# Low parts and sums of the first weight blocks of an up projection: VectorE in place of GpSimd

**Profiler page.** One profiled execution on the slowest core, in us unless ns is written; L12 is line 12 of the kernel. 1 busy time (PEld: TensorE's weight loads), 2 busy tenths in 40 slices (PEclk: granted clock), 3 DMA queues, 4 the chain that ended last, 5 costly groups with the idle time before them and its releaser, 6 DMA issues.

```text
span 1498.2 us, 25230 instructions
## 1 busy us (share of the span) xinstructions
PE 1408.5 (94%) x8844; PEld 1239.4 (83%) x8844; DVE 1016.6 (68%) x1689; ACT 719.1 (48%) x1217; POOL 198.7 (13%) x190
## 2 busy tenths in 40 slices
PE   7999988987999999999999999989789999999996
PEld 6888766676999999878798888768689999998784
DVE  3654165399999998544731777784899999984546
ACT  3222177436766667333223534461467676663231
POOL 0012110043222220000100100020432222200000
PEclk9999999998999999999988999999999999999998
DMA  5334342686877785543412211361577787752221
GB/s 191 104 106 146 91 131 76 207 174 134 163 156 169 162 163 167 211 152 138 148 47 85 63 61 62 103 226 43 139 148 158 169 164 154 171 175 100 84 70 63
DMA packets 229892, 197.67 MB, mean 132 GB/s; under 512 B 16914, under 2 KB 196930, under 8 KB 229394
## 3 DMA queue, kind: packets, MB, share of 16 engines
q1 hardware_dynamic: 179578, 161.33, 35.0%
q0 software_dynamic: 50240, 35.33, 14.7%
HBM read 180.08 MB, written 26.63 MB: 138 GB/s over the span
## 4 chain that ended last, share of the span: by engine, by line
PE 81%; DVE 10%; ACT 4%; issue 3%; DMA 1%; POOL 1%; SPq 0%; DVEq 0%; ACTq 0%; POOLq 0%
PE ps L890 36%; PE ps L1177 30%; PE ps L901 5%; PE ps L871 3%; PE ps L1329 2%; ACT w_hi L1478 1%; PE ps L965 1%; PE ps L999 1%; DVE x_reg L2196 1%; DVE w_lo L1980 1%; DVE x_reg L2200 1%; ACT attn_side L1462 1%; PE ps L1223 1%; DMA out_gla_p<-arena 1%; DVE x_reg L2178 1%
## 5 line engine op out<-in xcount | busy, mean ns | idle before, releaser
L890 PE MATMUL ps<-w_hi,xh_reg 128*128 128x512 f32 x768 | 308.0, 401 | 4.6 <-DVE x_reg L2178 2.5
L890 PE MATMUL ps<-w_hi,xl_reg 128*128 128x512 f32 x768 | 301.7, 393 | 0.0
L890 PE MATMUL ps<-w_lo,xh_reg 128*128 128x512 f32 x768 | 301.7, 393 | 0.0
L1980 DVE TENSOR_TENSOR w_lo<-raw,w_hi 128x2048 fp32r<-128x2048 f32 (+1 forms) x53 | 116.0, 2188 | 245.0 <-ACT w_hi L1478 245.0
L1177 PE MATMUL ps<-xh_reg,w_hi 128*128 128x288 f32 x704 | 211.9, 301 | 2.5 <-DVE arena L2308 2.3
L1177 PE MATMUL ps<-xl_reg,w_hi 128*128 128x288 f32 x704 | 207.3, 295 | 0.0
L1177 PE MATMUL ps<-xh_reg,w_lo 128*128 128x288 f32 x704 | 207.3, 294 | 0.0
L1478 ACT ACTIVATE w_hi<-raw 128x2048 fp32r<-128x2048 f32 (+1 forms) x55 | 100.9, 1834 | 218.8 <-PE ps L901 203.3
L890 PEld LDWEIGHTS ps<-w_hi,xh_reg 128*128 128x128 f32 x768 | 145.9, 190 | 36.6 <-issue 3.3
L890 PEld LDWEIGHTS ps<-w_hi,xl_reg 128*128 128x128 f32 x768 | 145.6, 190 | 31.3
L890 PEld LDWEIGHTS ps<-w_lo,xh_reg 128*128 128x128 f32 x768 | 145.9, 190 | 28.5
(11 more groups left out here) (243 smaller groups left out, 2580.8 us busy)
## 6 DMA issues: line engine op xcount, KB each, us to landing
raw<-in_ffn_w_up SPq DMA_DIRECT2D x132, 256.0 KB, 3.9
arena<-in_ffn_w_up SPq DMA_DIRECT2D x88, 256.0 KB, 3.4
raw<-in_ffn_w_down SPq DMA_DIRECT2D x40, 512.0 KB, 4.5
raw<-in_attn_w_in SPq DMA_DIRECT2D x24, 512.0 KB, 4.7
raw<-in_gla_w_in SPq DMA_DIRECT2D x24, 512.0 KB, 4.6
raw<-in_ffn_w_up POOLq DMA_DIRECT2D x44, 256.0 KB, 5.5
arena<-in_ffn_w_up POOLq DMA_DIRECT2D x44, 256.0 KB, 5.7
out_swa_s<-in_state_swa_kv SPq DMA_DIRECT2D x16, 496.0 KB, 6.5
```

The source lines that it names most:

```text
L890: mm = pe.matmul(out, lhs(i, a), rhs(i, b), start=first and i == 0 and a + b == 0, stop=last and i == ks - 1 and a == 1)
L1980: dve.tensor_tensor(w_lo[:, n % 2, 0:a], raw[:, n % 2, 0:a], w_hi[:, n % 2, 0:a].bitcast(F32), ALU.subtract).then_inc(lo_done, 1)
```

**Starting point.**

| what | value |
|---|---|
| time, median of 3 runs | 1498.1 us (1497.78 to 1498.28) |
| profiled execution: its own time, its span | 1499.95 us, 1498.2 us |
| busy: TensorE (PE), VectorE (DVE), ScalarE (ACT), GpSimd (POOL) | 1408.5, 1016.6, 719.1, 198.7 us |
| chain that ended last | PE 81%, DVE 10%, ACT 4%, issue 3% |
| VectorE, low part of a 128x1024 group in the loop (L2281) | 1.22 us each |
| VectorE, sum of two 128x512 blocks in the loop (L2290, L2296) | 0.68 us each |
| VectorE, low parts of the last rows of the features (L2205 at 354.19 us, two) | 1.01 us |
| VectorE, T3, T4 and low part of T1, 128x1152 (L2377, L2379, L2205) | 1.35 us each |
| ScalarE, a 128x1152 and a 128x1024 high part (L1606, L1635) | 1.15 us, 1.05 us |
| ScalarE, copy of a product (L1689) | 0.41 us |

**Task.**

```python
def conv_ffn(x, buf, w_up, conv_w, conv_b, w_down):
    T = x.shape[1]
    u = x @ w_up
    ext = jnp.concatenate([buf.astype(u.dtype), u], axis=1)
    y = conv_b + sum(conv_w[j] * ext[:, j:j + T] for j in range(CONV_W))
    val, gate = y[..., :D_FF], y[..., D_FF:]
    return (jax.nn.silu(gate) * val) @ w_down, ext[:, -(CONV_W - 1):]
...
        xp = layer_norm(DN_ALPHA * xp + mp, ln_mix_g[l], ln_mix_b[l])
        xs = layer_norm(DN_ALPHA * xs + ms, ln_mix_g[l], ln_mix_b[l])
        ...
        fp, cbp = conv_ffn(xp, buf0, ffn_w_up[l], ffn_conv_w[l], ffn_conv_b[l], ffn_w_down[l])
        fs, cbs = conv_ffn(xs, state_ffn_conv[l], ffn_w_up[l], ffn_conv_w[l], ffn_conv_b[l], ffn_w_down[l])
```

**Modification.** Unit 0's low parts of groups C and D move from GpSimd to VectorE: C between the low parts of T2 and of T1, D behind the low part of T4. Unit 1's S2 and S4 move to VectorE too, in front of `gate_rest(zero)`. GpSimd keeps the sums of unit 0 and the low parts of A(0), B(0) and A(1). The two guards on the order of the counts follow.

```diff
@@ lo_blocks, on VectorE
-                    if is_unit(j, 1, 2):
+                    if is_unit(j, 1 + (name == "A")):
                         dve.wait_ge(up_lo[name], times(j, 1, L))
@@ second_sum, on VectorE
-                    if is_unit(j, 2):
-                        dve.wait_ge(sums_ready, 2 * L + 4)
+                    if is_unit(j, 1):
+                        dve.wait_ge(sums_ready, 2 * L + 2)
@@ ffn, on VectorE
                             x_sum2[:, 0, :].rearrange("p (k n) -> p k n", k=4)[:, :, a:b])
+                lo_blocks("C", zero)
                 lo_part(l, 7, xTl[:, 0:4, SPLIT:NT], T1, xTh[:, 0:4, SPLIT:NT])
                 value_start(zero)
...
                 lo_part(l, 9, x_sums[:, 0, 1, :].rearrange("p (k n) -> p k n", k=4), T1,
                         x_sums[:, 0, 0, :].rearrange("p (k n) -> p k n", k=4))
+                lo_blocks("D", zero)
                 lo_rows(l, 10, 4, 8, 3 * P, NP)
                 lo_rows(l, 11, 4, 8, NP, NT)
+                second_sum(one)
+                fourth_sum(one)
                 gate_rest(zero)
                 lo_blocks("B", one)
@@ ffn, on GpSimd
                 rest_of_blocks("A", one)
                 add_blocks(one)
-                rest_of_blocks("C", zero)
-                sums(one)
-                rest_of_blocks("D", zero)
                 with pool.Fori(1, NJ // 2) as i:
```

**Effect.** Run time stayed within half a per cent, up by 0.48%.

| | before | after |
|---|---|---|
| time, median (7 runs each) | 1497.78 us (1493.36 to 1498.28) | 1504.68 us (1500.63 to 1506.69) |
| ratio after / before | | 1.0048, 95% interval 1.0031 to 1.0066 |
| profiled execution: its own time, its span | 1499.95, 1498.2 us | 1501.42, 1499.7 us |
| busy: PE, DVE, ACT, POOL | 1408.5, 1016.6, 719.1, 198.7 us | 1412.3, 1014.0, 719.1, 182.5 us |
| TensorE idle ahead of M6(0) / M4(0), first layer | 7.72 / 1.60 us | 4.04 / 4.35 us |

The kernel became slower by about 0.5% (1.0048 is not the quotient of the two medians, which is 1.0046). GpSimd lost 16 us of work, VectorE did more operations in less busy time, and TensorE, with the same instructions, is busy 3.8 us longer.

What follows compares the result with a forecast made beforehand. The prediction took VectorE, partly stretched by GpSimd, to bound the kernel where the change acts. Of 3.5 us gained at M6(0), 0.4 us would remain per layer, 0.8 us in all, giving 1497.3 us, range 1495.0 to 1500.8.

Steps and rivals of the forecast that it cites:

- VectorE's operations shrink: Ahead of M6(0): GpSimd stretches a 128x256 operation to 2.45 us (a like one took 0.42) and T2's low parts to 3.56 (about 1.5).
- M6(0) starts 3.5 us earlier: On TensorE, without GpSimd's work beside VectorE: M6(0) estimated at about 341.1 us, 3.5 us earlier.
- this shrinks to 0.4 us at M4(0): M4(0) at about 353.9 us against 354.32, as ScalarE's order waits for S2 of unit 1: 0.4 us gained per layer.
- One sum in it: VectorE's chain: T4's low part ends at about 349.8 us, then D 1.2, last rows 1.0, S2 0.7; S2 ready about 352.5.
- The likeliest case: Whole kernel: 0.4 us gained in each layer, 0.8 in all, 1497.3 us; chance 0.72 for within 0.2%.
- the strongest other way: Clock falls in TensorE's 4.4 us gap between M7(0) and M4(0): 1500.7 us; chance 0.15 for slower by over 0.2%.
- The slower way: Clock falls ahead of M4(0): M4 and part of M3 take some 1.7 us more per layer, less 0.4 gained; 1500.7 us.

**Why the prediction was wrong.**

The forecast was 1497.3 us with a range up to 1500.8; measured were 1504.68 us against 1497.78. The main cause is TensorE's clock: in the gap of 4.35 us ahead of M4(0) the granted clock fell from 1.00 to 0.50, and M4(0) and M3(0) behind it took 5.62 us instead of 3.30 in the first layer and 5.90 instead of 3.30 in the second.

**What held.** It was forecast that VectorE's operations shrink once GpSimd's work beside them is gone: the 128x256 operation fell from 2.45 to 0.42 us, and the two low parts of T2 from 3.56 to 1.43 us. By the Trainium skill ("SBUF — State Buffer", section "Who interferes with whom") a VectorE instruction with two SBUF inputs contends with a GpSimd instruction that reads SBUF, and the order of issue decides which of them blocks. The trace agrees: GpSimd's subtraction began at 338.41 us and VectorE's operation at 338.67 us, and the latter took 2.45 us beside it and 0.42 us without it. It was forecast that M6(0) starts 3.5 us earlier, and that this shrinks to 0.4 us at M4(0), because ScalarE's copy of M7(0) stands behind the rounding of B(1), and that behind S2(1) on VectorE. Counted from the transposes ahead of M1(1), M6(0) came 3.7 us and M4(0) 0.33 us earlier in the first layer, and the gap ahead of M4(0) was 4.35 us where 4.4 was forecast. One sum in it is loose: 349.8 us for the low part of T4 and the terms 1.2, 1.0 and 0.7 behind it make 352.7 us for S2(1), where 352.5 was put down. The trace has S2(1) at 352.88 us, which is 352.4 counted from the same transposes, as the three operations overlap a little (1.22, 1.02 and 0.68 us within 2.75). In the second layer the gain at M4(0) was 0.12 us.

**What failed.** The likeliest case took M4(0) and M3(0) at the full clock behind that gap, and put the fall of the clock aside as the strongest other way, with 0.15 for slower. The step that failed is that M4(0) starts at the full clock. The clock did fall in the gap, in both layers of the first traced execution of the changed kernel and in the first layer of a second one; in its second layer it fell 0.90 us after M4(0) had begun. So the gain of 0.33 and 0.12 us ahead of M4(0) became, counted to the end of M3(0), a loss of 1.99 and 2.48 us. With 22 matmuls put into the gap, every wait kept, the clock stayed at 1.00, M4 and M3 took 3.27 us, and the kernel took 1495.64 us against 1497.52 for the kernel before, ratio 0.999 (0.9977 to 1.0004): this shows the clock to be the main cause. By the Trainium skill ("TensorE: Matmul & The Clock Gate", Part 1, "What's actually happening") the throttled state is the default and activity releases it; the trace agrees, 1.00 at the start of the gap and 0.50 at its end with TensorE idle.

The evidence had been at hand. The forecast read of the gap ahead of M6(0) in the kernel before only that the clock fell within it, with a mean of 0.57. Split where the clock changes, the same view of that kernel shows when it fell:

```profile
336.90:337.99 1.09, 0.04 (x1) 0.00 (x0) 1.05 (x2) 1.09 (x3) 0.00 (x0) 1.00 0.59 132
337.99:344.66 6.67, 0.00 (x1) 0.00 (x1) 6.64 (x6) 3.28 (x8) 5.83 (x3) 0.50 0.43 117
```

TensorE's last matmul ahead of it ended at 333.93 us, and only 0.71 us of transposes came between; the clock was down 4.1 us after that matmul. A gap of 4.4 us without any work should not have been counted on to pass at the full clock.

**What set the gap.** Not the amount of VectorE's work but the order in which VectorE and ScalarE do theirs. With the low parts alone moved to VectorE, the kernel took 1492.86 us against 1497.52 for the kernel before; with the sums of unit 1 alone moved, 1501.89 us, with gaps of 4.68 us ahead of M4(0). With the whole change and ScalarE's copy of M7(0) put ahead of the rounding of B(1), the gap was 1.33 us in the first layer and 0.59 in the second, and the kernel took 1492.91 us against 1497.52, ratio 0.9976 (0.9963 to 0.9989).

**The size.** The slower way was priced at 1.7 us for M4 and part of M3 in each layer, less the 0.4 us gained, 2.6 us in all. That term was too small: in the first traced execution M4 and M3 took 2.32 and 2.60 us longer, since M4 and most or all of M3 ran at half, and the loss in the two stretches is 4.5 us. In the second it is 1.69 and 1.16 us. The medians differ by 6.9 us (the interval allows 4.6 to 9.9), so a part of the difference is not located. The two traced executions, 1501.42 and 1501.01 us, are at the quick end of the changed kernel's runs. Over all runs the median granted clock was 0.977 in the changed kernel, 0.983 in the 35 runs of the kernel before and 0.985 with the gap filled. By 2 x (1 - share) x span I estimate from this some 18 us more at half clock than before (69 against 51), worth up to 9 us, so the clock can account for the whole difference; where the rest of those stretches lie was not traced.

**What to carry to other kernels.**

A wait that VectorE no longer has for GpSimd can come back as a wait on TensorE through a third engine's order: before work is moved to the end of a chain, list what each engine that waits for it has standing behind it in its own order (here ScalarE's copy of M7(0), behind the rounding that waited for S2(1)). Price a gap on TensorE by the clock as well as by its length, and split the stretches of the kernel before where the granted clock changes, as a mean hides when it fell. Of a change in two parts, time each: here the low parts' move won 0.3% alone and the sums' move lost 0.3% alone.

**What was not expected of the hardware.**

The same gap ahead of M4(0) did not cost the same in every execution: in two traced executions of the changed kernel, two layers each, 4.33 to 4.35 us of idle time lost between 1.16 and 2.48 us, depending on when the clock fell, and once it fell 0.90 us after the matmuls had resumed. With ScalarE's copy of M7(0) put ahead of the rounding of B(1), the clock also fell in the second layer, for 3.41 us around M7(0), after a gap of only 1.75 us (a longer one, 4.04 us ahead of M6(0), had ended 6.8 us before M7(0) began):

```profile
1089.73 0.69 PE L1177 MATMUL ps<-x_sums,w_hi 128*128 128x288 f32 x2 [1.75 <-DVE x_sums L2205]
```

```profile
1089.94:1093.35 3.41, 2.88 (x12) 2.53 (x11) 3.04 (x4) 1.58 (x4) 1.15 (x1) 0.50 0.81 100
```

There it cost nothing, as M3(0) waited for VectorE in any case: M2(1) came 24.13 us after the transposes in both layers.
